# Four issue positions moved in the mixing stage of a two-block transformer kernel

**Trace summary.** The page is one execution under the profiler, slowest core; times in us unless marked ns, Lnnn a source line. Parts: engine busy times, 40 slices in busy tenths (PEclk is TensorE's granted clock), DMA queues, the critical chain, the costliest instruction groups (busy, mean ns, idle before and its releaser), DMA issues. The chain is left out here.

```text
span 2269.5 us, 34606 instructions
## 1 busy us (share of the span) xinstructions
PE 2107.5 (93%) x13268; PEld 1620.5 (71%) x13268; DVE 841.1 (37%) x2060; ACT 476.4 (21%) x1190; POOL 64.7 (3%) x84
## 2 busy tenths in 40 slices
PE   8989989888998989878999999999999998999998
PEld 6767765455777766545767778888868677788887
DVE  3464254335464345325363333211124523221112
ACT  1323321113323421103223221100012242201000
POOL 0230000000230000000000000000000000000000
PEclk9989989999999999999999999999999999999999
DMA  7321469996331379998541434444444332343441
GB/s 237 103 80 39 187 288 375 424 425 238 125 95 39 129 304 375 424 425 306 150 158 38 149 112 149 149 149 148 148 99 158 112 138 86 111 178 119 148 148 56
DMA packets 159158, 415.32 MB, mean 183 GB/s; under 512 B 36914, under 2 KB 50460, under 8 KB 135468
## 3 DMA queue, kind: packets, MB, share of 16 engines
q1 hardware_dynamic: 159020, 413.44, 49.2%
HBM read 407.56 MB, written 1.05 MB: 180 GB/s over the span
## 5 line engine op out<-in xcount | busy, mean ns | idle before, releaser
L2388 PE MATMUL bank<-hT,W 128*128 128x256 f32 x1408 | 320.3, 383 | 8.9 <-ACT b_gates L2557 5.0
L2388 PEld LDWEIGHTS bank<-hT,W 128*128 128x128 f32 x1408 | 264.5, 191 | 51.4 <-issue 14.7
L280 PE MATMUL bank<-hT,W 128*128 128x272 f32 (+1 forms) x1056 | 263.8, 407 | 6.2 <-ACT hT L1125 3.6
L280 PEld LDWEIGHTS bank<-hT,W 128*128 128x128 f32 (+1 forms) x1056 | 203.5, 196 | 56.6 <-issue 11.4
L3427 PE MATMUL bank<-hT,W 128*128 128x256 f32 x1024 | 223.6, 379 | 0.0
L3441 PE MATMUL bank<-u_hid,W 128*128 128x256 f32 x1024 | 223.3, 379 | 0.0
L3427 PEld LDWEIGHTS bank<-hT,W 128*128 128x128 f32 x1024 | 194.6, 190 | 27.3 <-issue 1.0
L3441 PEld LDWEIGHTS bank<-u_hid,W 128*128 128x128 f32 x1024 | 194.6, 190 | 26.5
L1621 PE MATMUL bank<-W,e_hs 128*32 128x256 f32 x1664 | 105.7, 413 | 29.0 <-DMA W<-in_w 25.1
L3507 DVE TENSOR_TENSOR hT<-hT,bank 128x256 f32<-128x256 f32 x128 | 53.9, 421 | 166.5 <-PE bank L3441 166.5
L1621 PEld LDWEIGHTS bank<-W,e_hs 128*32 128x32 f32 x1664 | 56.6, 119 | 79.7 <-DMA W<-in_w 29.8
(11 more groups left out here) (606 smaller groups left out, 2603.1 us busy)
## 6 DMA issues: line engine op xcount, KB each, us to landing
W<-in_w SPq DMA_DIRECT2D x104, 1024.0 KB, 16.6
W<-in_w_in SPq DMA_DIRECT2D x38, 2048.0 KB, 8.6
e_Wd<-in_w SPq DMA_DIRECT2D x56, 1024.0 KB, 13.8
W<-in_w_up SPq DMA_DIRECT2D x16, 2048.0 KB, 9.2
W<-in_w_down SPq DMA_DIRECT2D x16, 2048.0 KB, 7.7
e_w_ahead<-in_w SPq DMA_DIRECT2D x20, 1024.0 KB, 13.6
W<-in_w_out SPq DMA_DIRECT2D x8, 2048.0 KB, 8.0
e_Wd<-in_w SPq DMA_DIRECT2D x16, 512.0 KB, 10.5
```

Source lines behind the costliest of these rows:

```text
L280: mm = nc.tensor.matmul(bank[0:rows, 0:T], w[:, k, c0:c0 + rows], m.hT[:, k, :], start=(k == 0), stop=(k == KT - 1))
L2388: mm = nc.tensor.matmul(o[0:n, 0:S2], w[:, k, a:a + n], m.hT[:, k, :], start=(k == 0), stop=(k == KT - 1))
```

**Timings so far.**

- median of 3 runs: 2268.2 us (2265.45 to 2271.4)
- profiled execution: 2271.4 us, span 2269.5 us
- PE busy: 2107.5 us (93%)
- DVE busy: 841.1 us (37%)
- ACT busy: 476.4 us (21%)
- mean granted TensorE clock: 0.976 of full

**Computes.**

```python
def hybrid_layer(x, mem, ...):
    h = rms_norm(x, ln_mix)
    z = h @ w_in                     # q, k/v of three kinds, gates, GLA inputs, memory q, merge gates
    ...
    o_nsa = nsa_attention(n_q, n_kc, n_vc, n_ks, n_vs, n_kw, n_vw, n_g, ...)  # compressed + selected + window
    o_gla = gated_linear_attention(g_q, g_k, g_v, g_r, g_low, ...)
    o_mem = memory_attention(m_q, mem, mem_norm, mem_w_kv, ...)
    gates = jax.nn.sigmoid(merge + b_merge)
    merged = (gates[:, :, 0] * (o_nsa @ w_branch[0])
              + gates[:, :, 1] * (o_gla @ w_branch[1])
              + gates[:, :, 2] * (o_mem @ w_branch[2]))
    x = x + merged @ w_out
    h = rms_norm(x, ln_mlp)
    return x + jnp.square(jax.nn.relu(h @ w_up)) @ w_down
```

**Change tried.** Four pieces move in the order of their engine's queue. In layer 0 the mean-square product goes ahead of the third memory-key product instead of the fourth, as it does in layer 1 already. The squares of the heads go from 102.1 (`F.end("ks") + 0.2`) to 116 on ScalarE. The copy of the compressed values goes from 147 to 142 on VectorE, ahead of the gated unit's multiplies at 143.7 to 146.3. The four groups of exponentials of a native unit lie 0.1 steps apart instead of 0.75 on ScalarE.

```diff
@@ products, on_tensor
             yield F.start(("mk", j))
-            if j == (2 if l else 3):
+            if j == 2:
                 mean_square()
@@ heads2, on_scalar
-        yield F.end("ks") + 0.2
+        yield H
         for key in [("q", j) for j in range(4)] + ["kw", "ks"]:
             act.wait_ge(*F.made(S, key))
         nc.scalar.activation(rs[:, :, :], m.raw[:, 0:6, :], ACT.Square)
@@ heads2, on_vector
-        yield max(C + 16, H + 24)
+        yield max(C + 11, H + 24)
         dve.wait_ge(S["h_comp"], 1)
         nc.vector.tensor_scalar(m.vcmp[:, :], B[2][0:N_CMP, 0:P], 0.5, None, ALU.mult)
         dve.drain().then_inc(S["h_vcmp"], 1)
@@ native_sparse, on_scalar
             for i in range(4):
-                yield order(u, 5.6 + 0.75 * i)
+                yield order(u, 5.6 + 0.1 * i)
                 act.wait_ge(S["n_max"], u + 1)
                 for y in range(2):
                     nc.scalar.activation(p[:, i, y, 0:ns], p[:, i, y, 0:ns], ACT.Exp, bias=mx[:, i, y:y + 1], scale=0.125,
```

**Estimate beforehand.** The prediction took TensorE to bound the stretch, busy 93% of the span, and summed 3.4 + 5.8 + 2.8 + 4.4 = 16.4 us of added time to 2284.6 us. It predicted 2284 us, range 2275 to 2292.

**Effect.** Change in run time: +1.6%.

The changed kernel took 2303.65 us (median; 2301.96 to 2310.09) against 2268.2 us before: ratio 1.0158, 95% interval 1.0133 to 1.0184. It is slower by 35 us, more than twice the 16 us that were forecast. The profiled execution spans 2306.8 us, 37.3 us more than the one before.

What follows compares the result with a forecast made beforehand.

Steps and rivals of the forecast that it cites:

- TensorE is the bound, and the change can only add or take its waits: Second block's mixing stage: TensorE busy 93% of the span, so only its waits for ScalarE or VectorE matter.
- sum of waits that was forecast: Both layers' mixing stages: 3.4 + 5.8 + 2.8 + 4.4 = 16.4 us added, giving 2284.6 us.
- Mean square ahead of the third memory-key product: Layer 0 only: TensorE waits for VectorE's sum of squares with nothing else queued, losing about 3.4 us.
- Squares behind the gated unit's exponentials: ScalarE: squares queue behind two exponentials, so the mean product starts 2.9 us later a layer, 5.8 in all.
- Value copy ahead of the gated multiplies: VectorE: copy delays the multiplies and so the pair products; +1.4 us a layer, 2.8 in all.
- Exponentials drawn together: ScalarE, native units: a 1.67 us softmax wait goes, waits behind product copies grow; net +2.2 us a layer, 4.4 in all.
- Nothing behind the stage gives it back: After the mixing stage: no slack to recover the loss, since the MLP is TensorE's as well.
- The way to end on the other side: Mixing stages: earlier exponentials also remove other softmax waits (8.3 us, both layers) and stalls overlap fixed waits; about 2262 us.

**Why the prediction was wrong.**

It said slower, with 2284 us and a range up to 2292; it is 2303.65 us. The direction, the places and the sum of the waits were right, and the price of a wait was wrong.

- **TensorE is the bound, and the change can only add or take its waits: right as far as it went.** Idle time in the two mixing stages rose by 17.4 us; the sum of waits that was forecast is 16.4 us.
- **Mean square ahead of the third memory-key product: 3.4 us forecast.** The wait is 3.2 us. The two products behind it took 9.4 us instead of 7.1.
- **Squares behind the gated unit's exponentials: 5.8 us forecast.** The waits are 6.0 us; in the changed kernel the product behind each took 4.1 to 4.3 us instead of 2.7. Moved alone, it cost 6.0 us of time and no clock.
- **Value copy ahead of the gated multiplies: 2.8 us forecast.** Waits of 5.0 us came and 2.2 us of others went: 2.8. Moved alone it cost 5.6 us, of which its trace shows 2.5 us of idle time and 1.5 us of slower matmuls.
- **Exponentials drawn together: 4.4 us forecast.** Waits of 11.6 and 2.3 us came, 8.3 us went: 5.6. That the net is close is in part luck. The wait of the last unit of the sparse attention grew from 1.48 to 3.84 us a layer, as forecast; that of unit three, forecast to grow by 0.9, came out at 3.44; and the softmax waits that went were 4.2 us a layer instead of 1.67. The two misses, 2.5 us a layer each, cancel. Moved alone, the exponentials cost 13.3 us, since matmul time rose by 10.9 us as well.
- **Nothing behind the stage gives it back: right.** The MLP took 224.4 us, as before.
- **The way to end on the other side was that the earlier exponentials remove all softmax waits (8.3 us). They all went**, and it was not enough, because ScalarE's work on the product banks that TensorE needs next stood behind the exponentials.

The step that failed is the sum. It took each wait of TensorE as its own length and held the speed of the matmuls fixed, so the term for slower matmuls stood at nothing; it measured 15.9 us. **The main cause of the measured 35 us is new waits of TensorE in the mixing stages, 17.4 us, and the lower clock behind them, 15.9 us more matmul time for the same matmuls.** The profile before shows waits of at most 2.2 us in these stages once they are under way, and a granted clock of 0.99 and 1.00. The change made waits of 2.5 to 3.8 us, and the granted clock of the stages fell to 0.97; in the 5 us around the first of them it was 0.58.

The trace that the prediction was made from had such slow products too. In layer 0 one took 5.38 us behind a wait of 1.11 us and two small matmuls, where the same product of layer 1 took 3.70 us; and the first 32 matmuls of each stage took 8.71 and 8.83 us, where 32 take 7.07 us once under way:

```profile
1193.21 0.39 PE L2735 MATMUL bank<-b_room_n,k_rot 128*128 128x15 f32 x2 [1.11 <-ACT b_gqkv L2488]
1193.45 5.38 PE L2388 MATMUL bank<-hT,W 128*128 128x256 f32 x16
...
1663.80 8.83 PE L2376 MATMUL bank<-b_acc,W 128*128 128x256 f32 x32 [1.08 <-DVE b_acc L2594]
```

What shows that this is the cause and not chance: with spare matmuls put into the waits the changed kernel took 2284.3 us, 19 us less, although it did more work. Its stages shrank from 788.2 to 770.7 us and their clock was 1.00. What was left, 15.3 us over the kernel before as measured beside it (2269.0 us), is about what the forecast had as its whole sum (16.4 us). With the exponentials alone, the same filling took the time from 2282.3 to 2270.7 us, which is that of the kernel before (ratio 1.000, interval 0.9987 to 1.0014).

The Trainium skill, "TensorE: Matmul & The Clock Gate", in "Part 1: The HAM clock gate (the "warmup" mystery)", says that the array's clock passes a gate with two levels, 1.2 and 2.4 GHz, set by how busy the engine has been, and that the effect varies from run to run. The record agrees on both: matmuls of 379 ns took up to 774 ns, and 14 executions of the changed kernel had mean granted clocks from 0.963 to 0.975 and took from 2313.71 to 2291.59 us.

The four parts alone cost 12.0, 6.0, 5.6 and 13.3 us, 36.9 in sum, and together they cost 35: additive within their intervals (2.5 to 4 us either way for each). Three things stay open. Whether a given wait costs clock: with the squares alone, waits of 2.99 us cost none in the traced execution, and in the changed kernel they did. Moved alone, the mean square cost 12 us in the median, of which the trace of one execution shows 4.3 in the stages; the slower executions had a lower mean clock (0.970 to 0.972 against 0.974), but no trace shows where they lost it. And 4.1 us of the profiled difference lie in the first block, whose instructions are unchanged; its clock was lower in that execution (0.94 against 0.95). Over eight kernels with the same first block its end moved by 7.9 us, so this part is likely not the change's, and what moves it was not tried.

**What to carry to other kernels.**

On an engine that is busy nearly all the time, price a new wait at its length plus what the clock may take behind it: here 17.4 us of waits brought 15.9 us of slower matmuls. Look in the trace before for a product that takes longer than its twins; it shows that the clock falls at such places. When two engines' work is reordered, look first for the instruction that frees the bound engine's next buffer; four exponential groups in front of it cost more than an earlier softmax gave. Where a wait can't be moved, matmuls that nobody reads are worth trying in it: they won back 19 us of 35 here.

**What the runs showed of the hardware that was not expected.**

- The loss of clock is not settled by the length of the wait. Products of 16 matmuls directly behind waits of 0.9 to 1.5 us took 3.69 us every time in these traces, but in the kernel before one took 5.38 us, two small matmuls behind a wait of 1.11 us. Behind waits of 2.7 us they took from 3.69 to 6.75 us, behind 3.4 us 3.69 to 5.38, behind 3.84 us 5.12 to 6.49. Behind 2.99 us the heads' mean product took 2.84 us in one kernel and 4.26 in another.
- The times scatter with it. All executions of the kernel before lie between 2265.45 and 2273.56 us, and 14 of the changed kernel between 2291.59 us (mean granted clock 0.975) and 2313.71 us (0.963). At the same mean clock of 0.975 executions of the kernel before took 2269.5 to 2272.5 us, about 20 us less than the fastest of the changed kernel: near the 17.4 us of added idle time. The rest of the difference comes and goes with the clock.
